# One tile and the samples take all experts densely after the last wave; seven tiles stay gathered

## The chip, the cores and the metric

The kernel runs on one core of a Trainium2 chip, in Bass, with one instruction stream for each engine: PE (TensorE), DVE (VectorE), ACT (ScalarE), POOL (GpSimd) and SP (SyncE, which here only issues DMAs). Streams meet at semaphores. The metric is the device time of one execution in microseconds, the median over runs.

## The reference

One step of a one-layer encoder for 1024 prompt rows and 32 sample rows of width 1024, all in float32:

- RMSNorm, then one projection to the queries, keys and values of two attentions of 8 heads each (one with forgetting, one stick-breaking) and two gates.
- The gated outputs of both attentions go through an output matrix and are added to the input: this is `h`.
- PEER: `n2 = RMSNorm(h)`. For each of 8 heads a query picks the 16 best of 128 keys in two halves, then the 16 best of the 256 sums; each is one of 128 x 128 = 16384 experts. Expert e is a row `u[e]` and a row `v[e]` of 1024 numbers. The output is

```
out = h + sum over the 128 picks of  g * gelu(u[e] . n2) * v[e]
```

with g the softmax of the scores in each head. So each row of the input uses 128 experts, its own.

## The kernel before, in words

**Tiles and waves.** The 1024 prompt rows that give outputs are tiles 0 to 7 of 128 rows; tile 8 is the 32 samples (with the 16 meta rows in the projection). `WAVES` (L55) puts two tiles in a wave: 0 and 1, 2 and 3, 4 and 5, 6 and 7, and tile 8 alone in wave 4. A wave has up to three stages: `project` (only waves 0 to 2, three tiles each), `attend` (32 units of one head, one tile and one kind of attention; 16 in wave 4) and `merge` (output projection, norm, queries, picks). `merge` ends with `pick_experts` (L1448), which writes the 128 expert numbers of each row to `rows_u` and the gates to `gw`, and raises `named`.

**Gathered experts.** For slot k of a tile, POOL's `gather` (L693) fetches with one indirect DMA the 128 rows `[u | v]` that the 128 rows of the tile picked in their k-th place: 128 x 8 KB = 1.05 MB into one of 10 buffers `uv`. A lot is four slots. `dot` (L1360) on DVE multiplies u with the normed row `nr` and sums; `gelus` (L1105) on ACT; `weigh` (L1368) on DVE multiplies by the gates. Then each slot's weighted v is added, either on DVE into `held` (L1388), or on PE: ACT makes a diagonal matrix (`diagonals`, L1094) and `background` (L783) adds by two matmuls into PSUM `pv`. `ON_VECTOR` (L123) says how many of a lot's four sums are DVE's, by the kind of step that the lot stands beside. `close` (L1391) adds `pv` to `held`, which began as `h`; POOL stores it.

**Order.** All orders are written out by `Plan` (L193). A tile has 32 lots. The lots of the two tiles of wave g - 1 are spread by the weights `SHARE` (L119) over the steps of wave g: 64 in each of waves 1 to 3 (18 in project, 23 in attend, 23 in merge for waves 1 and 2; 32 and 32 for wave 3), 48 in wave 4 (18 and 30). Each engine takes the lots of a step, in its own stream, between the step's own instructions. `LEFT = 16` lots of tile 7 and 8 lots of the samples stand after wave 4 (L256). The samples' 32 rows x 128 slots are packed into 128 partitions x 32 slots by SP (`pack_samples`, L575), and folded by one matmul at the end (`fold`, L800).

**Loads.** SP issues weights in chunks of 1 MB through a ring of four (`load_chunk`, L560), the keys and values of a pair of heads (`load_pair`, L527), and others, each behind its waits. The `arena` of 22640 words a partition is cut anew for each stage (L346 to L404); three normed rows `nr`, the packed samples and `sel` have room of their own.

Of the kernel before, what the change touches and what calls it, by code (L numbers as in the profile page):

```python
# [24 lines left out]
P = 128  # L25
# [7 lines left out]
NS = 32  # L33
# [64 lines left out]
class Chain:  # L98
# [5 lines left out]
    def __call__(self, ins):  # L104
# [17 lines left out]
LEFT = 16  # L122
ON_VECTOR = {"project": 4, "y": 4, "h": 4, "outputs": 2, "merged": 2, "norm": 2, "turned": 2, "queries": 2, "halves": 0, "experts": 0,  # L123
             "samples": 1}
# [68 lines left out]
class Plan:  # L193


    def __init__(self):
# [46 lines left out]
        for g in range(1, len(WAVES)):  # L243
# [3 lines left out]
            first = self.tiles[g - 1][0] * LOTS  # L247
            count = self.tiles[g][0] * LOTS - first - (0 if g < len(WAVES) - 1 else LEFT)
# [7 lines left out]
        self.rest = range(SAMPLES * LOTS - LEFT, ALL_SLOTS // LOT)  # L256
# [23 lines left out]
ALL_SLOTS = (TILES - 1) * NK + NK // 4  # L280


def tile_of(k):
    return min(k // NK, SAMPLES)


def slots_to(t):

    return (t + 1) * NK if t < SAMPLES else ALL_SLOTS


def stream(nc, io, dram, keep, consts):
# [5 lines left out]
    ident, ident_b, masks, iota16 = consts["ident"], consts["ident_b"], consts["masks"], consts["iota16"]  # L298
# [4 lines left out]
    with ExitStack() as ctx:  # L303
# [3 lines left out]
        nr = [sb(f"nr{i}", [P, D]) for i in range(3)]  # L307
# [11 lines left out]
        rows_pk = sb("rows_pk", [P, NK // 4], U32)  # L319
        gw_pk = sb("gw_pk", [P, NK // 4])  # L320
        sel = sb("sel", [P, NS])
# [43 lines left out]
        mt = carve(KD, 2 * P)  # L365
# [38 lines left out]
        assert at[0] <= ARENA - D  # L404

# [54 lines left out]
        packed, sel_made, folded, cleared = sem("packed"), sem("sel_made"), sem("folded"), sem("cleared")  # L460
        closed, ended = sem("closed"), sem("ended")
# [3 lines left out]
        def normed_row(t):  # L465

            return nr[t % 3]

        def slot_index(k):
            t, j = tile_of(k), k - tile_of(k) * NK  # L470
            return rows_u[:, t % 4, j:j + 1] if t != SAMPLES else rows_pk[:, j:j + 1]

        def lot_gates(b):
            t, j = tile_of(b * LOT), b * LOT - tile_of(b * LOT) * NK
            return gw[:, t % 4, j:j + LOT] if t != SAMPLES else gw_pk[:, j:j + LOT]
# [47 lines left out]
        with nc.Block() as block:  # L523

            @block.sync
            def _(sp):
# [48 lines left out]
                def pack_samples():  # L575

                    t = SAMPLES
                    sp.wait_ge(named, t + 1)
                    sp.wait_ge(dotted, slots_to(t - 3))
                    for i in range(4):  # L580
                        part, cols = slice(i * NS, (i + 1) * NS), slice(i * NS, (i + 1) * NS)
                        sp.dma_start(rows_pk[part, :], rows_u[0:NS, t % 4, cols]).then_inc(packed, 16)
                        sp.dma_start(gw_pk[part, :], gw[0:NS, t % 4, cols]).then_inc(packed, 16)
                        if i:
                            sp.dma_start(nr[t % 3][part, :], nr[t % 3][0:NS, :]).then_inc(packed, 16)

# [66 lines left out]

                for g, tiles in enumerate(plan.tiles):
# [27 lines left out]
                    for ti, t in enumerate(tiles):  # L682
                        r = query_rows(t)
                        sp.wait_ge(h_added, 2 * tiles[0] + len(tiles) + ti + 1)
                        sp.dma_start(dram["h"][first_row(t):first_row(t) + r, :], xh[ti][0:r]).then_inc(h_stored, 16)
                    for c in range(8 + NW, CHUNKS):
                        load_chunk(g, c)
                    sp.wait_ge(h_stored, 16 * (tiles[-1] + 1))
                pack_samples()

            @block.gpsimd
            def _(pool):
# [11 lines left out]
                def store_tile(t):  # L704
                    r = query_rows(t)
                    pool.wait_ge(ended, t + 1)
                    at = t * P
                    dst = io["y_p"][at:at + P, :] if t != SAMPLES else io["y_s"]
                    pool.dma_start(dst, held[t % 2][0:r]).then_inc(y_stored, 16)

                def load_tile(t):

                    r = query_rows(t)
                    pool.wait_ge(h_stored, 16 * (plan.tiles[[t in x for x in plan.tiles].index(True)][-1] + 1))
                    if t >= 2:
                        pool.wait_ge(y_stored, 16 * (t - 1))
                    if t == SAMPLES:
                        nc.gpsimd.memset(held[t % 2][:], 0.0).then_inc(cleared, 1)
                        pool.wait_ge(cleared, 1)
                    pool.dma_start(held[t % 2][0:r], dram["h"][first_row(t):first_row(t) + r, :]).then_inc(h_in, 16)  # L720

                for k in range(slots):
                    t, j = tile_of(k), k - tile_of(k) * NK
                    if j == 0:
                        if t != SAMPLES:
                            pool.wait_ge(named, t + 1)
                        else:
                            pool.wait_ge(packed, 16 * 11)
# [4 lines left out]
                store_tile(TILES - 1)  # L733
                pool.wait_ge(y_stored, 16 * TILES)

            @block.tensor
            def _(pe):
# [62 lines left out]
                def fold():  # L800

                    pe.wait_ge(sel_made, 1)
                    pe.wait_ge(closed, 1)
                    for c in range(2):
                        mm = nc.tensor.matmul(pv[0:NS, c * BANK:(c + 1) * BANK], sel[:], held[SAMPLES % 2][:, c * BANK:(c + 1) * BANK],
                                              start=True, stop=True)
                    mm.then_inc(folded, 1)
# [19 lines left out]
                def merge(g):  # L827
# [59 lines left out]
                    def turn_normed():  # L887
                        for ti, t in enumerate(tiles):
# [4 lines left out]
                            for f in range(KD):  # L893
                                mm = nc.tensor.transpose(pturn[:, f, 0:r], nr[t % 3][0:r, f * P:(f + 1) * P], ident[0:r, 0:r])
# [136 lines left out]
                for b in plan.rest:  # L1031
                    background(b - 1)
                background(plan.rest[-1])
                fold()

            @block.scalar
            def _(act):
# [104 lines left out]
                def merge(g):  # L1142
# [15 lines left out]
                    def norm():  # L1158
                        for ti, t in enumerate(tiles):
                            r = query_rows(t)  # L1160
                            act.wait_ge(h_added, 2 * tiles[0] + len(tiles) + ti + 1)
                            if t >= 3:
                                act.wait_ge(dotted, slots_to(t - 3))
                            row = nr[t % 3][0:r]
# [143 lines left out]

                for g in range(len(WAVES)):
# [4 lines left out]
                for b in plan.rest:  # L1314
                    diagonals(b - 1)
                    gelus(b)
                diagonals(plan.rest[-1])

            @block.vector
            def _(dve):  # L1320
# [39 lines left out]
                def dot(b):  # L1360
                    row = normed_row(tile_of(b * LOT))
# [29 lines left out]
                def close(t):  # L1391

                    dve.wait_ge(summed, dve_slots[slots_to(t)])
                    dve.wait_ge(valued, pe_slots[slots_to(t)])
                    ins = nc.vector.tensor_tensor(held[t % 2][:], held[t % 2][:], pv[:], ALU.add)
                    if t == SAMPLES:
                        ins.then_inc(closed, 1)
                        dve.wait_ge(folded, 1)
                        ins = nc.vector.tensor_copy(held[t % 2][0:NS], pv[0:NS])
                    ins.then_inc(ended, 1)  # L1400
# [47 lines left out]
                def pick_experts(t, ti, part):  # L1448
# [3 lines left out]
                    if part == 0:  # L1452
                        if t:
# [5 lines left out]
                    elif part in (1, 2):  # L1459
                        heads = range(4 * part - 4, 4 * part)  # L1460
                        top16([sc[0:r, h] for h in heads], [cand[0:r, h] for h in heads],
# [281 lines left out]
```

## Time and profile before

| | us |
|---|---|
| median of 3 runs | 4226.0 (4222.43 to 4232.14) |
| span of the profiled execution | 4221.9 |
| PE busy with matmuls | 3201.1 (76%) |
| DVE busy | 2854.8 (68%) |
| ACT busy | 1198.4 (28%) |
| POOL busy | 1367.6 (32%) |
| moved by DMA | 1367.21 MB, 324 GB/s over the span |

The profiled execution's span is its time from the first to the last instruction of the program; the time of a run is some 4 us longer. A share of busy time is an average over stages with different limits, so it is read by stage. In the windows below, the DMA share is the mean busy share of the 16 DMA engines.

### The profile page before, as it was taken

How to read it: one execution, taken by the hardware profiler on the slowest of the kernel's cores; microseconds unless marked ns; L12 is line 12 of the kernel's file. 1: busy time of each engine (PE TensorE's matmuls, PEld its weight loads, DVE VectorE, ACT ScalarE, POOL GpSimd, SP SyncE). 2: the span in 40 equal slices, each digit the busy share in tenths (PEclk: the TensorE clock that was granted, in tenths of full speed). 3: DMA queues.
4: the chain of work that ended last, by engine and by line, in shares of the span. 5: the costliest groups of instructions: out<-in, count | busy, mean ns of one | idle time of the engine just before them, and what ended most of it. 6: DMA issues, size and time to landing. Idle time of an engine off the chain costs nothing.

```text
span 4221.9 us, 32194 instructions
## 1 busy us (share of the span) xinstructions
PE 3201.1 (76%) x9766; PEld 1661.7 (39%) x9766; DVE 2854.8 (68%) x5552; ACT 1198.4 (28%) x2584; POOL 1367.6 (32%) x1086
## 2 busy tenths in 40 slices
PE   6989918869887677859887759997586677768565
PEld 3345613325445333425454424554262233334222
DVE  2012285778767966768766978886889767467865
ACT  1223102126521112126631116664111245111100
POOL 0000011444433322433333324443434333434463
PEclk9976959878888878978888878998798788878777
DMA  3422346999999958998989888999999888999997
GB/s 122 138 69 102 113 174 229 401 401 384 382 401 380 369 198 304 410 373 353 345 359 392 316 301 347 379 386 383 380 398 364 302 333 339 400 418 384 383 419 324
DMA packets 296027, 1367.21 MB, mean 324 GB/s; under 512 B 36056, under 2 KB 96624, under 8 KB 149392
## 3 DMA queue, kind: packets, MB, share of 16 engines
q0 software_dynamic: 154464, 1116.02, 66.1%
q1 hardware_dynamic: 110480, 222.78, 14.8%
q10 hardware_dynamic: 30912, 26.35, 1.9%
q8 instruction: 81, 1.33, 0.1%
q14 instruction: 90, 0.74, 0.0%
HBM read 1329.52 MB, written 35.10 MB: 323 GB/s over the span
## 4 chain that ended last, share of the span: by engine, by line
DVE 22%; DMA 12%; PE 11%; ACT 5%; issue 5%; SPq 2%; POOL 1%; ACTq 0%; DVEq 0%; POOLq 0%
DVE uv L1365 10%; DMA uv<-expert_uv,rows_u 8%; PE pv L796 5%; DVE held L1388 2%; SPq L537 2%; DVE arena L1356 1%; PE pb L906 1%; DMA uv<-expert_uv,rows_pk 1%; DMA arena<-scratch_gates 1%; POOL uv L699 1%; PE pb L854 1%; PE pb L749 1%; ACT L1140 1%; PE pb L879 1%; DVE arena L1426 1%
## 5 line engine op out<-in xcount | busy, mean ns | idle before, releaser
L699 POOL DMA_INDIRECT uv<-expert_uv,rows_u x1024 | 1311.7, 1281 | 2203.1 <-PE pv L796 1225.8
L796 PE MATMUL pv<-uv,diag 128*128 128x512 f32 x2344 | 1263.8, 696 | 404.2 <-ACT diag L1102 329.5
L1365 DVE CUSTOM_DVE_ANT_0 uv<-uv,nr 128x1024 f32<-128x1024 f32 x1056 | 1240.8, 1220 | 195.5 <-DMA uv<-expert_uv,rows_u 160.9
L796 PEld LDWEIGHTS pv<-uv,diag 128*128 128x128 f32 x2344 | 511.4, 226 | 1062.0 <-issue 984.0
L965 PE MATMUL pb<-arena 128*128 128x512 f32 (+1 forms) x1440 | 651.9, 611 | 35.5 <-ACT arena L1249 35.5
L1388 DVE SCALAR_TENSOR_TENSOR held<-uv,wgt,held 128x1024 f32<-128x1024 f32 x470 | 603.9, 1285 | 16.6 <-DVE wgt L1376 0.3
L1109 ACT ACTIVATE gel<-dots 128x4 f32<-128x4 f32 x264 | 54.2, 205 | 1878.3 <-DVE dots L1365 1810.2
L965 PEld LDWEIGHTS pb<-arena 128*128 128x128 f32 (+1 forms) x1440 | 266.6, 189 | 398.4 <-issue 357.5
L749 PE MATMUL pb<-arena 64*128 64x512 f32 (+6 forms) x544 | 274.1, 621 | 166.2 <-DMA arena<-scratch_c_p 94.2
L778 PE MATMUL pb<-arena 128*128 128x64 f32 (+3 forms) x1728 | 248.7, 290 | 35.2 <-ACT o L1091 35.2
L778 PEld LDWEIGHTS pb<-arena 128*128 128x128 f32 (+3 forms) x1728 | 229.9, 197 | 102.1 <-issue 66.3
L906 PE MATMUL pb<-arena 128*128 128x256 f32 (+1 forms) x1280 | 261.3, 364 | 2.2 <-ACT arena L1175 2.2
L906 PEld LDWEIGHTS pb<-arena 128*128 128x128 f32 x1280 | 228.4, 195 | 42.1 <-issue 12.9
L1102 ACT ACTIVATE diag<-ident,wgt 128x128 f32<-128x128 f32 x586 | 196.4, 391 | 80.4 <-PE pv L796 54.5
L749 PEld LDWEIGHTS pb<-arena 64*128 64x128 f32 (+1 forms) x544 | 101.6, 218 | 284.7 <-issue 145.4
L1355 DVE SCALAR_TENSOR_TENSOR arena<-arena 128x144 f32<-128x144 f32 (+4 forms) x72 | 59.9, 832 | 215.9 <-ACT arena L1056 215.9
L720 POOL DMA_DIRECT2D held<-scratch_h x9 | 5.4, 603 | 578.1 <-DVEq L1486 577.8
L766 PE MATMUL pb<-ident,arena 128*128 128x128 f32 (+3 forms) x864 | 141.6, 299 | 59.5 <-ACT arena L1080 59.1
L1376 DVE TENSOR_TENSOR wgt<-gel,gw 128x4 f32<-128x4 f32 x256 | 41.8, 163 | 205.0 <-ACT gel L1109 205.0
L1347 DVE SCALAR_TENSOR_TENSOR arena<-arena,cq,pb 128x512 f32<-128x512 f32 (+5 forms) x136 | 70.9, 557 | 148.0 <-PE pb L753 86.5
L1109 ACT ACT_TABLE_LOAD x123 | 157.8, 1283 | 5.6 <-ACT arena L1249 3.5
L1080 ACT ACTIVATE arena<-pb 128x512 f32<-128x512 f32 (+2 forms) x224 | 93.5, 451 | 197.5 <-PE pb L766 196.7
(149 smaller groups left out, 2631.3 us busy)
## 6 DMA issues: line engine op xcount, KB each, us to landing
arena<-w_stream SPq DMA_DIRECT2D x80, 1024.0 KB, 9.3
arena<-w_main SPq DMA_DIRECT2D x60, 1024.0 KB, 9.5
uv<-expert_uv,rows_u POOLq DMA_INDIRECT x1024, 10.9
scratch_gates<-arena ACTq DMA_DIRECT2D x32, 256.0 KB, 9.7
arena<-scratch_gates SPq DMA_DIRECT2D x8, 1024.0 KB, 22.2
o<-x SPq DMA_DIRECT2D x14, 512.0 KB, 15.1
arena<-scratch_c_p SPq DMA_DIRECT2D x8, 520.0 KB, 8.2
arena<-x_t SPq DMA_DIRECT2D x8, 512.0 KB, 5.6
```

The source lines that it names most:

```text
L699: pool.indirect_dma_start(out=uv[k % NU][:].rearrange("p a n -> p (a n)"), out_offset=None, in_=io["expert_uv"][:, :], in_offset=bass.Indi ...
L749: mm = nc.tensor.matmul(pb[0:r, m % 3, 0:c1 - c0], qt[k][pair % 2][half, tj * P:tj * P + r], kt[k][pair % 2][half, c0:c1], start=True, sto ...
L766: mm = nc.tensor.transpose(pb[0:w, 3 + i % 2, j * P:j * P + r], prob[k][plan.kind_no[n] % 2][0:r, c0:c0 + w], ident[0:r, 0:r])
L778: mm = nc.tensor.matmul(po[0:r], probt[n % 2][0:w, slot, 0:r], vt[k][pair % 2][0:w, slot, hh * DH:(hh + 1) * DH], start=j == 0, stop=j == ...
L796: mm = nc.tensor.matmul(pv[:, c * BANK:(c + 1) * BANK], diag[n % ND][:], uv[k % NU][:, 1, c * BANK:(c + 1) * BANK], start=n == first, stop ...
L906: mm = nc.tensor.matmul(pb[:, 4 + h % 2, half * 2 * P:half * 2 * P + width], wring[n % NW][:, (f * 2 + half) * P:(f * 2 + half + 1) * P], ...
L965: mm = nc.tensor.matmul(pb[0:r, proj.bank(g, c, ti), :], x_turned(ti, half * 4 + f, r), w[:, f, :], start=half == 0 and f == 0, stop=half ...
L1080: ins = nc.scalar.activation(probt[n % 2][:, whole[0]:whole[-1] + 1, 0:r], src[:, 0:len(whole), 0:r], ACT.Copy)
L1102: nc.scalar.activation(diag[n % ND][:], ident[:], ACT.Copy, scale=wgt[b % 2][:, k % LOT:k % LOT + 1]).then_inc(diag_made, 1)
L1109: nc.scalar.activation(gel[b % 2][:], dots[b % 2][:], ACT.Gelu).then_inc(gelu, 1)
L1365: nc.vector.tensor_tensor_reduce(out=u, in0=u, in1=row[:], scale=1.0, scalar=0.0, op0=ALU.mult, op1=ALU.add, accum_out=dots[b % 2][:, k % ...
L1388: nc.vector.scalar_tensor_tensor(out=held[t % 2][:], in0=v, scalar=w[:, k % LOT:k % LOT + 1], in1=held[t % 2][:], op0=ALU.mult, op1=ALU.ad ...
```

## The change

**Constants.** Tiles 0 to 6 stay gathered (224 lots); tile 7 and the samples, `WD` = 160 columns, are dense. `BUDGET` gives each wave its number of lots; 40 more stand beside the dense stage, all four sums on DVE. The packing of the samples and the fold go.

```
-LEFT = 16
+GATHERED = 7
+DENSE = tuple(range(GATHERED, TILES))
+WD = P * (len(DENSE) - 1) + NS
+STRIP = 32
+STRIPS = WD // STRIP
+GROUP = 4
+GROUPS = WD // GROUP
+SUPER = 4
+SUPERS = NK // SUPER
+NUB = 4
+NWT = 3
+DLOTS = 40
+BUDGET = (0, 60, 58, 50, 16)
...
+             "samples": 1, "dense": 4}
...
+        for i in range(DLOTS):
+            b = self.before + i
+            self.kind_of[b] = "dense"
+            self.dots_in[i * NK // DLOTS] = b
+            self.sums_in[i * NK // DLOTS + 1] = b
```

**In the waves.** The normed rows are written into the space of the merged rows (`nrow`); SP stores those of gathered tiles to HBM (`n2`) and POOL loads them into `nr` (now two) at a tile's first gather. The turned normed rows of tile 7 and the samples are stored as `xd` (1024 x 160), and their picks and gates as `picks`.

```
+                            sp.wait_ge(nr_ready, t + 1)
+                            sp.dma_start(dram["n2"][first_row(t):first_row(t) + r, :], nrow[ti][0:r]).then_inc(n2_stored, 16)
...
+                            act.wait_ge(h_ready, 2 * (tiles[-1] + 1))
+                            row = nrow[ti][0:r]
```

**The gate table.** After wave 4 each dense row i gets a 128 x 128 matrix, entry (b, a) the sum of the gates of its picks of expert 128 a + b, as a product of two one-hot matrices. DVE makes them for four rows at a time (`hots`), PE multiplies (`table`), ACT copies out, SP stores five strips of 32 rows, 2.1 MB each.

```
+                    for j in range(GROUP):
+                        i = n * GROUP + j
+                        nc.vector.tensor_scalar(hot_row[n % 2][:, j, :], iota[:], et[:, 0, i:i + 1], et[:, 2, i:i + 1], ALU.is_equal, ALU.mult)
+                    nc.vector.tensor_tensor(hot_col[n % 2], et[:, 1, cols].unsqueeze(2).to_broadcast([P, GROUP, P]),
+                                            iota[:].unsqueeze(1).to_broadcast([P, GROUP, P]), ALU.is_equal).then_inc(hot_made, 1)
...
+                    for j in range(GROUP):
+                        mm = nc.tensor.matmul(pb[:, 3 + n % 3, j * P:(j + 1) * P], hot_col[n % 2][:, j, :], hot_row[n % 2][:, j, :],
                                               start=True, stop=True)
```

**The dense stage.** 128 blocks e of 128 experts. SP loads U turned (512 KB a block from a new input, ring of 4), V for four blocks at once (2 MB, ring of 2) and the table's part (328 KB for four blocks, in runs of 512 bytes, ring of 3). PE: scores of block e; for each super of four blocks, eight groups of four matmuls with V. Beside that DVE and ACT take a lot every 3.2 blocks.

```
+                    for k in range(KD):
+                        mm = nc.tensor.matmul(pb[:, e % 2, 0:WD], ub[e % NUB][:, k, :], xd[:, k, :], start=k == 0, stop=k == KD - 1)
...
+                    for b in range(SUPER):
+                        mm = nc.tensor.matmul(pb[:, 2 + n % 4, 0:WD].rearrange("p (g t) -> p g t", t=STRIP),
+                                              vb[s % 2][:, b, dc * P:(dc + 1) * P], wt[s % NWT][:, :, b, :], start=b == 0, stop=b == SUPER - 1)
...
+                    for e in range(NK):
+                        act.wait_ge(s_done, e + 1)
+                        if e >= 2:
+                            act.wait_ge(w_ready, e - 1)
+                        nc.scalar.activation(gl[e % 2], pb[:, e % 2, 0:WD], ACT.Gelu).then_inc(s_gelu, 1)
+                        if e in plan.dots_in:
+                            gelus(plan.dots_in[e])
...
+                    for e in range(NK + SUPER):
+                        if e < NK:
+                            weigh_block(e)
+                        if e in plan.sums_in:
+                            weigh(plan.sums_in[e])
+                        if e in plan.dots_in:
+                            dot(plan.dots_in[e])
+                        if e >= SUPER:
+                            for dc in range(2 * (e % SUPER), 2 * (e % SUPER) + 2):
+                                add_block(e // SUPER - 1, dc)
```

`weigh_block` multiplies the GELU of a block's 160 columns with its gates; `add_block` adds a 128 x 160 group from PSUM to `acc`. SP's loads wait as follows: U of block e for the scores of e - 4, V for the values two supers back. At the end PE turns `acc` back (16 transposes), DVE adds `h`, SP stores.

## Rows read from the trace of the kernel before

**Rows 1.** Windows of the six stages: stretch, busy of each engine, clock, DMA share, GB/s
```profile
core 0: us, PE busy (x) PEld busy (x) DVE busy (x) ACT busy (x) POOL busy (x), PEclk, DMA share, GB/s
0.00:615.00 615.00, 470.76 (x1414) 249.31 (x1414) 181.72 (x612) 117.40 (x311) 13.41 (x22) 0.82 0.37 122
615.00:1518.00 903.00, 708.82 (x2078) 373.11 (x2078) 680.91 (x1316) 266.44 (x553) 321.22 (x251) 0.84 0.91 357
1518.00:2493.00 975.00, 759.91 (x2318) 411.36 (x2318) 720.91 (x1345) 299.38 (x611) 334.72 (x260) 0.84 0.87 338
2493.00:3301.00 808.00, 622.53 (x2120) 344.62 (x2120) 660.04 (x1229) 305.70 (x597) 322.18 (x256) 0.86 0.94 375
3301.00:3955.00 654.00, 477.50 (x1568) 219.76 (x1568) 434.73 (x786) 181.90 (x423) 240.24 (x200) 0.80 0.93 363
3955.00:4222.00 267.00, 161.60 (x268) 63.50 (x268) 176.53 (x269) 27.60 (x92) 135.82 (x98) 0.78 0.92 376
```

**Rows 2.** Windows: three project or attend without and with lots, merges, wave 4, rest
```profile
40.00:276.00 236.00, 222.02 (x538) 83.44 (x537) 24.26 (x58) 38.92 (x65) 0.00 (x0) 0.98 0.36 109
632.00:921.00 289.00, 226.74 (x537) 101.73 (x536) 200.44 (x291) 55.78 (x92) 101.56 (x72) 0.89 0.87 340
921.00:1194.00 273.00, 235.51 (x796) 127.48 (x796) 218.76 (x352) 160.34 (x349) 110.80 (x91) 0.81 0.96 378
1861.00:2173.00 312.00, 271.63 (x1004) 159.09 (x1004) 246.05 (x362) 189.90 (x395) 113.08 (x91) 0.82 0.87 338
2521.00:2919.00 398.00, 356.15 (x1352) 198.91 (x1352) 333.55 (x465) 253.11 (x465) 164.34 (x132) 0.88 0.93 366
391.00:615.00 224.00, 133.28 (x497) 90.60 (x496) 118.60 (x440) 19.39 (x28) 11.39 (x11) 0.78 0.48 176
1194.00:1518.00 324.00, 236.64 (x700) 133.94 (x700) 257.85 (x658) 45.71 (x103) 108.87 (x88) 0.85 0.93 370
2173.00:2493.00 320.00, 236.95 (x700) 134.46 (x700) 256.03 (x656) 45.95 (x104) 109.47 (x88) 0.85 0.88 345
2919.00:3301.00 382.00, 259.27 (x754) 142.75 (x752) 312.37 (x744) 49.62 (x125) 151.47 (x119) 0.86 0.95 383
3301.00:3600.00 299.00, 219.67 (x848) 98.54 (x849) 202.62 (x285) 135.65 (x289) 98.26 (x83) 0.77 0.86 322
3600.00:3955.00 355.00, 257.83 (x723) 121.22 (x721) 232.11 (x501) 46.25 (x135) 141.99 (x117) 0.82 0.98 397
3955.00:4142.00 187.00, 111.50 (x184) 44.00 (x184) 129.73 (x202) 20.92 (x70) 105.11 (x75) 0.77 1.01 411
```

**Rows 3.** DMA queues on the page; packets of the stretch 3955 to 4142
```profile
q0 software_dynamic: 154464, 1116.02, 66.1%
q1 hardware_dynamic: 110480, 222.78, 14.8%
...
DMA packets 11010, 76.78 MB, mean 411 GB/s; under 512 B 1580, under 2 KB 1580, under 8 KB 1708
```

**Rows 4.** Waits from 3955 to 4142: who waited, total us, times, longest
```profile
DVE uv L1365 <- DMA uv<-expert_uv,rows_u: 44.0, 39, 2.1
POOL uv L699 <- DVE held L1388: 43.6, 17, 6.1
POOL uv L699 <- PE pv L796: 24.1, 25, 1.9
```

**Rows 5.** Groups of instructions on DVE by form: busy, mean ns, idle before
```profile
L1365 DVE CUSTOM_DVE_ANT_0 uv<-uv,nr 128x1024 f32<-128x1024 f32 x1056 | 1240.8, 1220 | 195.5 <-DMA uv<-expert_uv,rows_u 160.9 <-DMA uv<-expert_uv,rows_pk 27.8 <-DVE arena L1433 4.8
L1388 DVE SCALAR_TENSOR_TENSOR held<-uv,wgt,held 128x1024 f32<-128x1024 f32 x470 | 603.9, 1285 | 16.6 <-DVE wgt L1376 0.3
...
L1569 DVE TENSOR_TENSOR arena<-arena 128x512 f32<-128x512 f32 x16 | 11.1, 693 | 0.6
...
L1347 DVE SCALAR_TENSOR_TENSOR arena<-arena,cq,pb 128x144 f32<-128x144 f32 x16 | 5.6, 352 | 75.4 <-PE pb L753 75.4
...
L1483 DVE TENSOR_TENSOR gw<-arena 128x128 f32<-128x128 f32 x8 | 2.3, 292 | 0.3
```

**Rows 6.** Timeline of PE from 475 us: start, us, line, shape, count
```profile
474.55 12.79 PE L906 MATMUL pb<-arena 128*128 128x256 f32 x55
487.18 1.05 PE L919 MATMUL pb<-skt,arena 128*128 128x128 f32 x8
```

More of the change, by code:

```diff
@@ L246, in __init__ @@
             steps += [(("merge", g, s), name[0], SHARE[name[0]]) for s, name in enumerate(merge_steps(self.tiles[g]))]
-            first = self.tiles[g - 1][0] * LOTS
-            count = self.tiles[g][0] * LOTS - first - (0 if g < len(WAVES) - 1 else LEFT)
+            first = sum(BUDGET[:g])
+            count = BUDGET[g]
+            assert first + count <= self.tiles[g][0] * LOTS
             total, done = sum(w for _, _, w in steps), 0
@@ L255, in __init__ @@
                     self.kind_of[b] = kind if g < len(WAVES) - 1 else "samples"
-        self.rest = range(SAMPLES * LOTS - LEFT, ALL_SLOTS // LOT)
+        self.before = sum(BUDGET)
+        assert self.before + DLOTS == ALL_SLOTS // LOT
+        self.dots_in, self.sums_in = {}, {}
+        for i in range(DLOTS):
[3 more added lines that the diff above has]
+            self.sums_in[i * NK // DLOTS + 1] = b
     def on_dve(self, k):
@@ L306, in stream @@
         uv = [sb(f"uv{i}", [P, 2, D]) for i in range(NU)]
[L307 removed]
+        nr = [sb(f"nr{i}", [P, D]) for i in range(2)]
         held = [sb(f"held{i}", [P, D]) for i in range(2)]
@@ L364, in stream @@
         ot = carve(KD, 2 * P)
-        mt = carve(KD, 2 * P)
+        mt_flat = carve(KD * 2 * P)
+        mt = mt_flat.rearrange("p (k n) -> p k n", k=KD)
+        nrow = [mt_flat[:, i * D:(i + 1) * D] for i in range(2)]
         top = [carve(2, HEADS, TOPK) for _ in range(2)]
@@ L1030, in _ @@
                     merge(g)
[L1031 to L1034, printed above, removed]
+                dense()
             @block.scalar
@@ L1307, in project, with dense @@
                         behind(("project", g, c))
+                def dense():
+                    diagonals(plan.before - 1)
+                    act.wait_ge(pk_turned, 1)
+                    for c in range(3):
+                        nc.scalar.activation(et[:, c, :], pb[:, c, 0:WD], ACT.Copy).then_inc(et_out, 1)
+                    for n in range(GROUPS):
+                        i, j = n // (STRIP // GROUP), n % (STRIP // GROUP)
+                        act.wait_ge(tab_made, n + 1)
+                        if j == 0 and i >= 2:
+                            act.wait_ge(strip_stored[i % 2], 16 * (i // 2))
+                        nc.scalar.activation(strip[i % 2][:, :, j * GROUP:(j + 1) * GROUP],
+                                             pb[:, 3 + n % 3, :].rearrange("p (t e) -> p e t", t=GROUP), ACT.Copy).then_inc(tab_out, 1)
+                    for e in range(NK):
+                        act.wait_ge(s_done, e + 1)
+                        if e >= 2:
+                            act.wait_ge(w_ready, e - 1)
+                        nc.scalar.activation(gl[e % 2], pb[:, e % 2, 0:WD], ACT.Gelu).then_inc(s_gelu, 1)
+                        if e in plan.dots_in:
+                            gelus(plan.dots_in[e])
                 for g in range(len(WAVES)):
@@ L1313, in _ @@
                     merge(g)
[L1314 to L1317, printed above, removed]
+                dense()
             @block.vector
@@ L1654, in constants @@
+                dense()
 def constants(nc, consts):
```

296 lines of the change are left out of this document (226 added, 70 removed).

## The prediction

> **What bounds the kernel now.** I read the stages first, as windows of the trace: the stage without lots, four waves, and the lots left over [rows 1]. After the first 615 us the 16 DMA engines are busy 0.87 to 0.94 of every stage, while PE and DVE are each busy 0.60 to 0.82 of it: no compute engine is full anywhere. The windows inside the waves [rows 2] show where the engines leave DMA time unused: 0.87 and 0.88 in attend and merge of wave 2, against 0.98 in the merge of wave 4. The last stage has nothing but lots. In its full stretch the gathers fill the queue, 411 GB/s at a share of 1.01 [rows 2, 3], and DVE waits 44 us for them in 39 places while POOL waits little for its ring [rows 4]. There a lot of four gathers (4 x 1.05 MB) costs 4.19 MB / 411 GB/s = **10.2 us**, whatever the engines do. So bytes set the last stage, and bytes together with chains of small dependent steps set the waves.
>
> **Bytes of the change.** Tile 7 and the samples made 128 + 32 = 160 gathers of 1.05 MB: 168 MB go. The dense stage reads U and V of all 16384 experts once, 2 x 67 MB = 134 MB, writes the gate table (5 strips x 2.1 MB = 10.5 MB) and reads it again. That is 155 MB. Storing and reloading the normed rows adds 7 MB. The bytes are the same within 6 MB of 1367 MB. No time can come from traffic, only from using DMA more evenly, so the question is where the change leaves DMA idle.
>
> **Wave 0**: 615 us, taken unchanged. The normed rows now lie in the merged rows' space, and the store of them is issued by SP ahead of chunks 12 to 15, whose ring waits for queries anyway. ACT's norm waits for both h halves, 1 or 2 us. Cover: the query matmuls. Without it two stores of 512 KB would cost some 3 us a wave. The wait on ring rows of a tile three back goes. I set these edits at zero.
>
> **Waves 1 to 3** lose 4, 6 and 14 lots (64 each to 60, 58, 50). The plan spreads them: project 18 to 17 in waves 1 and 2; attend 23 to 22, 23 to 21, 32 to 25; merge 23 to 21, 23 to 20, 32 to 25. What is a lot worth there? The merges of waves 2 and 3 do the same own work, with 23 and 32 lots, in 320 and 382 us [rows 2]: 62 / 9 = 6.9, and with wave 1's 324 averaged in, **6.7 us** a lot. Attend grows by 39 us from wave 1 to 2 with the longer keys, at 23 lots both; a further 39 leaves 398 - 351 = 47 us for 9 lots, **5.2 us**. Projection without lots takes 236 us and with 18 takes 289: **2.9 us**. So wave 1 saves 2.9 + 5.2 + 13.4 = 22, wave 2 saves 2.9 + 10.4 + 20.1 = 33, wave 3 saves 7 x 5.2 + 7 x 6.7 = 83; together 138 us, and 2686 becomes 2548. Bounds: 24 lots at 2.9 (70 us) and at the full DMA price of 10.2 (245 us). I keep to the middle because these prices are differences of the very stages.
>
> **Wave 4** goes from 48 lots to 16 (attend 18 to 6, merge 30 to 10). At 10.2 each it would fall by 326 to 328; at 5.2 and 6.7 by 62 + 134 to 458. From below: the merge of wave 0 takes 224 us for two full tiles without lots; one tile of 32 rows halves most of it, about 120; with 10 lots at 6.7 that is 187, and I take 200. Attend was 299; 12 lots at something near 9 leave 185. Its own chain of 16 units over 1072 keys and the four loads of the cache stay. Together **385 us**, a gain of 269.
>
> **Table stage, new.** The picks come back by DMA and are turned, copied and split: about 10 us. Each of 40 groups needs on DVE four 128x128 operations (at most 0.29 each) and one of 128x512 (0.69) [rows 5]: up to 1.85 us, 74 in all; I take 68, as scalar operands on one input may be cheaper. PE (four 128x128 in about 0.5 us [rows 6]) and ACT follow inside. Then the last strip is stored and the first weights come, 12 us. **90 us**, bounds 75 to 130. The gather ring fills its 10 slots early in it and DMA then idles: this is the stage that pays nothing back but 10 gathers.
>
> **Dense stage, new.** DMA: 150 gathers, 157 MB at 411 GB/s = 383 us; U and V, 132 MB after the four blocks loaded early. Plain loads ran at 222.78 MB in 14.8% of 4222 us, 356 GB/s, small pieces included [rows 3]; between that and 411 I take 385: 343 us. The table's 10.5 MB in 512-byte runs, at 356: 29 us. Sum 755; at a use of 0.95 (between the merges' 0.88 to 0.98 and the rest's 1.01) **790 us**, bounds 730 and 900. Beside it DVE: 40 lots with all four sums on DVE, 4 x (1.22 + 1.29) [rows 5] = 10 us each, 400; 128 blocks of a weighing and two additions of 160 columns, about 0.33 + 2 x 0.36 (from the 128x128 and the 128x144 operation [rows 5]), 134. DVE 534 us. PE: 16 matmuls of 160 columns a block; 55 of 256 columns take 12.79 us [rows 6], 0.233 each, so 0.145 for 160: 2.3 us a block, 297 us, or about twice that at half clock. ACT: one GELU of 160 columns a block and one of four a lot, under 80 us, hidden. All lie below 790, so DMA ends last. DVE's order puts the next block's weighing behind a lot's dots, and PE may run only two blocks ahead; I count that in the 0.95. The rings of U (4 blocks) and V (2 times 4 blocks) let SP's loads run ahead meanwhile.
>
> The rule that speaks hardest against the change: the Trainium skill, "DMA: Bandwidth & Descriptors", Specifications, puts HBM traffic of one core at about 358 GB/s. By that the dense stage's 300 MB would take 838 us. Here the trace disagrees, 411 GB/s in one core's stage, and I use the trace.
>
> **Tail**: eight last value groups and their additions, 16 transposes, two additions of 1024 columns, the store: **15 us**. The old tail, closing, folding and storing, was as long.
>
> **Sum**: 615 + 2548 + 385 + 90 + 790 + 15 = 4443 us of span, against 4222: 221 longer. Before, the profiled span and the median of the runs (4226.0) differ by 4 us, so I forecast **4447, rounded 4445 us**. In words: 24 lots leave the waves at 6 us each and 32 leave wave 4 at 8, and 16 more lots than before stand in a last stage that pays 10.2 for every one, plus 390 us for 134 MB of experts, plus a stage in which DMA idles.
>
> **Rivals.** *A, DMA sets the waves too.* If a lot removed from a wave gives back its full share of the wave, not the marginal 5 to 7, the waves shrink more. Wave 3 is 808 / 64 = 12.6 us a lot and its DMA share is 0.94, which speaks for it; wave 2's 0.87 and the 62 us for 9 lots speak against. At 12.6, 24 lots give 302, wave 4 falls to its floor near 330, and with a dense stage at 411 GB/s throughout (730) the span is 615 + 2384 + 330 + 85 + 730 + 15 = 4159: **4163 us, faster**. The turning point: with 10.2 a lot in waves 1 to 3 (2441), 328 in wave 4 and 725 in the dense stage, the sum is 4209 + 4. Chance 0.11; a landing near that point, no change, 0.04.
>
> *B, the dense stage is bound by its order.* DVE waits for a gathered row with the next weighing behind it; PE then lacks ready weights, frees no U block, SP stops, and the two queues take turns rather than overlap. For it: DVE in lots and blocks is already 534 of 790 and PE at half clock near 590; in wave 2 DMA falls to 0.87 by such chains. Against: 10 ring slots and 2 supers of V. At a use of 0.80 the stage takes 755 / 0.80 = 944 us: **4600 us**. Chance 0.20.
>
> *C, wave 4 does not shrink*, since its chain of units, cache loads and picks sets it: 458 us and the rest as forecast: **4520**. Chance 0.15. The forecast itself: 0.50.
>
> **Numbers.** A measurement of this kernel tells 0.2% (8 us) from no change; its runs lie within 10 us. The range runs from 4230, just on the near side of rival A, to 4630, past B; 2 in 10 are left out. Faster 0.11, same 0.04, slower 0.85.
>
> **What would show it.** The last stage should be 780 to 800 us with DMA at 0.95 or more, DVE waiting for gathers, PE about a third busy. Between wave 4's end and the first dense block 90 us with DMA near zero. Waves 1 to 3 should take 880, 940 and 725 us and wave 4 385. I am wrong by rival A if waves 1 to 3 together are below 2450, by B if the dense stage is over 870 with DMA below 0.88, and by C if wave 4 is over 440. A dense stage clearly under 730 us would mean that DMA moves plain rows faster than any row here shows.

## The result and the profile after

The changed kernel takes **4431.43 us** (4428.14 to 4438.49 in 4 runs) against 4224.22 us before: a ratio of **1.0491**, 95% interval 1.0475 to 1.0507. The forecast was 4445 us, slower. The profiled execution has a span of 4426.1 us, 204 us above the 4221.9 of before.

Windows of the changed kernel, cut where the last tile of each wave is named (columns as in [rows 1]): wave 0, waves 1 to 4, table stage, dense stage, tail.

```profile
core 0: us, PE busy (x) PEld busy (x) DVE busy (x) ACT busy (x) POOL busy (x), PEclk, DMA share, GB/s
0.00:615.00 615.00, 470.72 (x1414) 249.27 (x1414) 181.35 (x611) 117.44 (x310) 13.52 (x23) 0.82 0.37 125
615.00:1497.00 882.00, 689.92 (x2049) 365.50 (x2050) 663.44 (x1287) 261.75 (x541) 306.24 (x238) 0.84 0.89 351
1497.00:2420.00 923.00, 738.59 (x2261) 401.75 (x2260) 679.30 (x1280) 290.33 (x587) 309.52 (x238) 0.84 0.85 332
2420.00:3153.00 733.00, 594.49 (x2011) 337.70 (x2010) 571.14 (x1087) 279.55 (x543) 262.25 (x206) 0.83 0.87 340
3153.00:3529.00 376.00, 289.48 (x1171) 152.21 (x1169) 215.98 (x442) 112.82 (x267) 83.43 (x67) 0.73 0.72 262
3529.00:3624.00 95.00, 63.41 (x386) 50.66 (x386) 71.73 (x212) 26.08 (x48) 3.75 (x4) 0.91 0.53 210
3624.00:4402.00 778.00, 584.34 (x3976) 579.36 (x3977) 490.55 (x894) 42.49 (x167) 184.77 (x153) 0.87 0.98 387
4402.00:4426.00 24.00, 11.94 (x90) 11.34 (x88) 5.55 (x12) 0.00 (x0) 0.57 (x1) 0.83 0.13 50
```
The kernel before, cut at the same landmarks (the last name of each wave), waves 1 to 4 and the lots alone. The cuts of [rows 1] lay a few microseconds earlier.

```profile
615.00:1527.00 912.00, 716.64 (x2093) 376.51 (x2094) 689.30 (x1326) 267.92 (x558) 324.83 (x254) 0.84 0.91 357
1527.00:2503.00 976.00, 759.19 (x2321) 410.92 (x2319) 721.82 (x1345) 299.38 (x611) 336.32 (x261) 0.84 0.87 338
2503.00:3322.00 819.00, 631.99 (x2132) 348.54 (x2133) 671.03 (x1240) 309.51 (x602) 326.76 (x259) 0.86 0.94 374
3322.00:3950.00 628.00, 460.94 (x1541) 212.89 (x1539) 409.62 (x755) 176.60 (x411) 229.48 (x192) 0.80 0.93 363
3950.00:4222.00 272.00, 161.60 (x268) 63.50 (x268) 181.34 (x276) 27.60 (x92) 136.80 (x99) 0.78 0.93 377
```
These windows show where the 204 us come from. Wave 0 is unchanged. Waves 1 to 3 fall by 30, 53 and 86 us (169 for 24 lots), wave 4 by 252 (32 lots). That is 421. The 272 us of lots alone give way to 95 + 778 + 24 = 897, which is 625 more. 625 - 421 = 204. In the dense stage DMA is at 0.98 and 387 GB/s, PE at 0.75, DVE at 0.63. Waves 3 and 4 now use DMA less well than before (0.87 and 0.72, before 0.94 and 0.93), and the table stage uses half of it (0.53). Share times length gives, as an estimate from these windows, how long DMA is busy and idle: busy about 3510 us before and 3520 after, idle about 710 before and 905 after. So nearly all of the 204 us is idle DMA time, some 130 of it in waves 1 to 4, 45 in the table stage and 20 in the tail.

The page's DMA rows, of the changed kernel:

```profile
DMA packets 334346, 1363.83 MB, mean 308 GB/s; under 512 B 37608, under 2 KB 120160, under 8 KB 207520
...
q0 software_dynamic: 132048, 950.59, 53.9%
q1 hardware_dynamic: 171184, 384.34, 23.7%
```
1363.83 MB against 1367.21: the bytes hardly fell. The gathers' queue gave up 165 MB [rows 3], the plain queue took 162 more.

Waits from 3624 to 4402, changed kernel (who waited, total us, times, longest):

```profile
POOL uv L828 <- DVE held L1583: 600.0, 39, 86.4
...
PE pb L947 <- DMA arena<-expert_u_t: 188.5, 20, 19.7
```
POOL waits for free slots, and no wait of DVE for a gather is listed in this stage; in the page's groups DVE waits for them 22 us in the whole kernel, before 161 [rows 5]. What comes late is U: PE waits 189 us for it in 20 stretches. The chain of waits that ends last in this stage, by line, is loads of U and the matmuls (L947 and L958) that follow them:

```profile
by line: DMA arena<-expert_u_t 62.4%; PE pb L947 23.7%; PE pb L958 13.6%; SPq L726 0.5%; issue 0.1%
```

Groups of instructions from 3529 to 3624, changed kernel (busy, mean ns, idle before): the one-hot rows of the table stage.

```profile
L1853 DVE TENSOR_SCALAR arena<-iota,arena 128x128 f32<-128x128 f32 x160 | 44.5, 344 | 9.7 <-ACT arena L1488 9.1 <-PE pb L938 0.5
...
L1854 DVE TENSOR_TENSOR arena<-arena,iota 128x512 f32<-128x512 f32 x40 | 27.5, 688 | 0.0
```
The records of these two lines add up to 72 us; as each overlaps the next a little, they fill 66 us of the stage's 95, from 3544.5 to 3610.3.

### The profile page after: what moved, and what is told of

Same layout as the page of the kernel before. It is cut to its first block, busy times and chain, and to the rows that moved or that the text cites. A ratio compares the mean times of both kernels' runs of the same rounds, so it can differ in the third digit from the quotient of the medians.

```text
span 4426.1 us, 39881 instructions
## 1 busy us (share of the span) xinstructions
PE 3442.9 (78%) x13352; PEld 2147.8 (49%) x13352; DVE 2879.1 (65%) x5821; ACT 1130.5 (26%) x2463; POOL 1164.1 (26%) x928
## 2 busy tenths in 40 slices
DMA packets 334346, 1363.83 MB, mean 308 GB/s; under 512 B 37608, under 2 KB 120160, under 8 KB 207520
## 3 DMA queue, kind: packets, MB, share of 16 engines
q1 hardware_dynamic: 171184, 384.34, 23.7%
## 4 chain that ended last, share of the span: by engine, by line
PE 25%; DVE 16%; DMA 14%; ACT 4%; issue 3%; SPq 1%; ACTq 0%; POOL 0%; DVEq 0%
DMA arena<-expert_u_t 11%; DVE uv L1560 6%; PE pv L920 5%; PE pb L947 4%; PE pb L1085 3%; PE pb L958 3%; PE pb L1144 2%; PE pb L873 2%; PE pb L1058 2%; PE pb L902 2%; PE pb L1033 1%; DVE arena L1548 1%; DVE arena L1853 1%; DVE held L1583 1%; PE pb L890 1%
## 5 line engine op out<-in xcount | busy, mean ns | idle before, releaser
L828 POOL DMA_INDIRECT uv<-expert_uv,rows_u x896 | 1149.7, 1283 | 2620.3 <-DVE held L1583 1292.0
L1560 DVE CUSTOM_DVE_ANT_0 uv<-uv,nr 128x1024 f32<-128x1024 f32 x896 | 1044.5, 1219 | 27.8 <-DMA uv<-expert_uv,rows_u 22.2
L920 PE MATMUL pv<-uv,diag 128*128 128x512 f32 x1496 | 803.3, 694 | 217.8 <-ACT diag L1278 184.6
L1583 DVE SCALAR_TENSOR_TENSOR held<-uv,wgt,held 128x1024 f32<-128x1024 f32 x522 | 670.7, 1285 | 19.2 <-DVE wgt L1571 0.8
L920 PEld LDWEIGHTS pv<-uv,diag 128*128 128x128 f32 x1496 | 326.4, 227 | 621.6 <-issue 586.1
L947 PE MATMUL pb<-arena 128*128 128x160 f32 x2048 | 335.8, 322 | 199.3 <-DMA arena<-expert_u_t 188.5
L947 PEld LDWEIGHTS pb<-arena 128*128 128x128 f32 x2048 | 317.7, 208 | 204.6 <-DMA arena<-expert_u_t 193.4
L958 PE MATMUL pb<-arena 128*128 128x160 f32 x2048 | 302.8, 302 | 0.0
L958 PEld LDWEIGHTS pb<-arena 128*128 128x128 f32 x2048 | 290.4, 193 | 0.2 <-DVE arena L1871 0.2
L1085 PE MATMUL pb<-arena 128*128 128x256 f32 (+1 forms) x1280 | 276.3, 378 | 3.3 <-ACT arena L1350 3.3
L1085 PEld LDWEIGHTS pb<-arena 128*128 128x128 f32 x1280 | 241.4, 209 | 42.6 <-issue 11.2
L1862 DVE TENSOR_TENSOR arena<-arena 128x160 f32<-128x160 f32 x128 | 41.3, 324 | 277.4 <-ACT arena L1500 261.6
L1500 ACT ACTIVATE arena<-pb 128x160 f32<-128x160 f32 x128 | 38.1, 299 | 535.3 <-PE pb L947 535.3
L890 PE MATMUL pb<-ident,arena 128*128 128x128 f32 (+3 forms) x864 | 149.1, 312 | 28.4 <-ACT arena L1256 27.3
```

The lines of the kernel that those rows point to most:

```text
L828: pool.indirect_dma_start(out=uv[k % NU][:].rearrange("p a n -> p (a n)"), out_offset=None, in_=io["expert_uv"][:, :], in_offset=bass.Indi ...
L890: mm = nc.tensor.transpose(pb[0:w, 3 + i % 2, j * P:j * P + r], prob[k][plan.kind_no[n] % 2][0:r, c0:c0 + w], ident[0:r, 0:r])
L920: mm = nc.tensor.matmul(pv[:, c * BANK:(c + 1) * BANK], diag[n % ND][:], uv[k % NU][:, 1, c * BANK:(c + 1) * BANK], start=n == first, stop ...
L947: mm = nc.tensor.matmul(pb[:, e % 2, 0:WD], ub[e % NUB][:, k, :], xd[:, k, :], start=k == 0, stop=k == KD - 1)
L958: mm = nc.tensor.matmul(pb[:, 2 + n % 4, 0:WD].rearrange("p (g t) -> p g t", t=STRIP), vb[s % 2][:, b, dc * P:(dc + 1) * P], wt[s % NWT][: ...
L1085: mm = nc.tensor.matmul(pb[:, 4 + h % 2, half * 2 * P:half * 2 * P + width], wring[n % NW][:, (f * 2 + half) * P:(f * 2 + half + 1) * P], ...
```

## The experiments

All kernels below are the changed one with one edit, unless said otherwise, and times are medians against the kernel before on the same chip.

### Lots back into waves 1 to 3

```
-DLOTS = 40
-BUDGET = (0, 60, 58, 50, 16)
+DLOTS = 16
+BUDGET = (0, 64, 64, 64, 16)
```

> Of the 40 lots beside the dense stage 24 go back to waves 1 to 3 (64 each), 16 stay. Theory (dense stage set by bytes, 10.2 us a lot; waves 1 to 3 at 169 us for 24 lots, 7.1 each, as the two profiles show): dense stage 778 to 533, waves +169, device time about 4355. Rival A (a lot in a wave costs its full 12.6 us): waves +302, about 4488. Rival B (dense stage set by the order of its instructions): the stage falls by less than 120, time 4480 or more.

Measured 4388.8 us, ratio 1.0394 (1.0373 to 1.0415), 34 us above the theory. Its windows for wave 4 and the dense stage:

```profile
3325.00:3706.00 381.00, 291.98 (x1170) 153.75 (x1168) 217.14 (x442) 113.01 (x267) 84.53 (x68) 0.71 0.72 262
3800.00:4358.00 558.00, 545.78 (x3972) 544.05 (x3973) 267.06 (x580) 39.94 (x143) 65.67 (x54) 0.98 0.93 357
```
Waves 1 to 3 take 172 us more (they end at 3325 rather than 3153), 7.2 us a lot, as the theory had it and far from rival A's 12.6. The dense stage falls by 220 rather than 245, and PE is now busy 546 of 558 us. Rivals A and B both fall, and a new limit shows.

### No lot beside the dense stage

```
+DLOTS = 0
+BUDGET = (0, 64, 64, 64, 32)
```

> No lot beside the dense stage; waves 64, 64, 64, 32. Theory: dense stage near 385 us (145 MB at about 385 GB/s is 377; PE alone needs 297), waves 1 to 3 +169, wave 4 +16 x 7.9 = 126, device time about 4333. Rival A: waves +302 and wave 4 +202, about 4540. Rival B: a dense stage that its chain holds at 500 us or more.

Measured 4485.8 us, ratio 1.0626 (1.0602 to 1.0651), 153 us above the theory. Windows of wave 4 and of the dense stage:

```profile
3326.00:3807.00 481.00, 374.46 (x1364) 179.84 (x1362) 315.69 (x606) 148.03 (x343) 156.80 (x126) 0.78 0.86 335
3901.00:4455.00 554.00, 539.83 (x3960) 539.84 (x3961) 120.54 (x374) 38.21 (x126) 0.00 (x0) 0.98 0.72 258
```
The dense stage is 554 us, not 385, with no lot in it. DMA has room (0.72), DVE is busy 121 us and ACT 38, PE 540. The timeline of PE there (start, us, line, shape, count), and the chain of waits from 3950 to 4400 by line:

```profile
4101.73 2.23 PEld L958 LDWEIGHTS pb<-arena 128*128 128x128 f32 x16
4101.86 2.34 PE L958 MATMUL pb<-arena 128*128 128x160 f32 x16
...
4103.90 2.23 PEld L947 LDWEIGHTS pb<-arena 128*128 128x128 f32 x16
4104.03 2.33 PE L947 MATMUL pb<-arena 128*128 128x160 f32 x16
```
```profile
by line: PE pb L958 50.2%; PE pb L947 49.8%
```
The chain is PE alone. A block has 8 matmuls with U and 8 with V, but each group shows x16: a float32 matmul of this kernel stands in the trace as two records, here 0.136 us each. So a block is 32 records, 4.34 us, 555 us in all. The prediction had taken the 55 records of [rows 6] for 55 matmuls. Rival B's number (500 or more) came out, by a mechanism that it did not name: not the order of waits but PE's plain work.

### Half of the scores, to test that reading

```
-                    for k in range(KD):
+                    for k in range(KD // 2):
...
```

on top of the kernel without dense lots (the last of the four matmuls now closes the sum).

> The run without lots beside the dense stage (e2), with the scores summed over only the first 4 of 8 parts of the 1024 columns of U (so the scores are half sums; all bytes are still loaded). In e2 the stage took 554 us with PE busy 540 and DMA at 0.72: each 160-column matmul shows as two records of about 0.136 us, so 32 records a block are 4.34 us. New theory (PE sets the stage where fewer than about 17 lots stand beside it): 24 records a block, 3.25 us, the stage falls by 25% to about 417 us, device time about 4350. Rival (loads of 512 KB and 2 MB from one queue cannot go faster than 258 GB/s): the stage stays above 520, time above 4450.

Measured 4355.7 us (ratio 1.0309, 1.0283 to 1.0334). The dense stage's window:

```profile
3913.00:4335.00 422.00, 406.77 (x2967) 405.80 (x2968) 120.19 (x373) 38.24 (x126) 0.00 (x0) 0.98 0.91 337
```
422 us (forecast 417) and DMA at 0.91, with all bytes still loaded: without lots PE's records set the stage, and the plain queue can do 337 GB/s at least.

### U loaded once

```
-                        if e + NUB < NK:
-                            load_u(e + NUB)
...
-                    pe.wait_ge(u_in[e % NUB], 16 * (e // NUB + 1))
+                    pe.wait_ge(u_in[e % NUB], 16)
```

> Only the first four blocks of U are loaded, and all later blocks use those (the scores of blocks 4 to 127 are of the wrong experts' U); 65 MB less. Theory (bytes): dense stage falls by about 65 MB / 0.4 = 160 us to about 620, device time about 4270. Rival B (order): it stays within 30 us of 778. In the trace the waits of PE for U (190 us) must go; if another wait takes their place, that names what is late next.

Measured 4283.6 us (ratio 1.0143, 1.0116 to 1.0170). Window of the dense stage, and what PE waits for in it:

```profile
3632.00:4259.00 627.00, 561.01 (x3970) 557.96 (x3971) 489.42 (x893) 42.77 (x167) 183.80 (x153) 0.95 0.96 377
```
```profile
PE pb L956 <- DMA arena<-expert_uv: 59.6, 11, 10.2
```
65 MB less take 151 us off the stage, forecast 160. This is what the bytes would give, and rival B's number (within 30 us of 778) is excluded. By itself the run doesn't tell bytes from a late load, since it takes away both; that DMA is busy 0.98 of the changed kernel's stage, and the kernel with another order on SP below, speak for the bytes. The wait for U is gone; PE now waits 60 us for V, and its own work (561 of 627) is next.

### The kernel before with 24 more lots at its end

```
-LEFT = 16
+LEFT = 40
```

> The kernel before with 24 more lots taken out of wave 4 and put into the stretch of lots alone (LEFT 40). Theory: the last stretch grows by 24 x 10.2 = 245 us and wave 4 shrinks by 24 x 7.9 = 190, so 55 us slower than before, about 4279. Rival A (a lot in wave 4 costs its full 13.6 us): 4224 + 245 - 326, about 4143.

Measured 4270.0 us (ratio 1.0111, 1.0089 to 1.0134). Windows of wave 4 and of the lots alone:

```profile
3322.00:3759.00 437.00, 320.95 (x1265) 159.53 (x1263) 267.55 (x525) 130.09 (x305) 125.57 (x99) 0.77 0.79 298
3759.00:4270.00 511.00, 296.99 (x496) 117.41 (x496) 341.06 (x518) 51.61 (x172) 267.77 (x192) 0.78 0.96 391
```
Wave 4 falls from 628 to 437, 8.0 us a lot; the last stretch grows from 272 to 511, 10.0 a lot. The theory had 4279, 9 us more than measured; rival A's 4143 is excluded. This is the core of the change without anything dense in it: a lot that leaves a wave gives back less than it costs alone.

### Wave 4 without lots

```
+DLOTS = 56
+BUDGET = (0, 60, 58, 50, 0)
```

> Wave 4 without any lot, 56 beside the dense stage. Theory: wave 4 from 376 to about 250 us (its merge near 120, attend near 115, start 15), dense stage 16 x 10.2 = 163 longer, device time about 4468. Rival C (its own chain sets wave 4): wave 4 stays at 350 or more, time about 4570.

Measured 4491.4 us (ratio 1.0630, 1.0607 to 1.0653). Windows of attend, merge and the dense stage:

```profile
3149.00:3304.00 155.00, 121.68 (x602) 65.15 (x600) 66.86 (x73) 69.07 (x170) 2.74 (x2) 0.52 0.30 90
3304.00:3456.00 152.00, 108.26 (x391) 73.24 (x390) 58.43 (x218) 9.48 (x22) 5.63 (x4) 0.63 0.40 140
3544.00:4467.00 923.00, 607.14 (x3984) 596.31 (x3984) 643.50 (x1100) 44.11 (x183) 281.79 (x217) 0.83 0.99 399
```
The time is 23 us above the theory. Wave 4 alone is 307 us, 155 + 152, not 250. So rival C had a grain of truth: the chain of small steps is long, and the 16 lots cost only (376 - 307) / 16 = 4.3 us each. The 16 more lots beside the dense stage cost 145 us, 9.1 each.

### Eight lots beside the table stage

```
+TLOTS = 8
-DLOTS = 40
+DLOTS = 32
...
+                    for n in range(GROUPS + 1):
+                        if n < GROUPS:
+                            hots(n)
+                        if n - 1 in plan.at_group:
+                            weigh(plan.at_group[n - 1])
+                        if n in plan.at_group:
+                            dot(plan.at_group[n])
```

(ACT's and PE's parts of a lot likewise, one to three groups later.)

> Eight of the 40 lots are moved from the dense stage into the table stage, one after every fifth group, with three of four sums on PE. Theory: they use DMA time that is idle there and cost DVE 8 x (4.6 + 1.5) = 49 us, while the dense stage falls by 8 x 10.2 = 82; device time 33 lower, about 4398. Rival (the table stage's 10 early gathers are all that it can hide, since a lot then waits for its own gathers): no change, 4431 within 10.

Measured 4392.7 us (ratio 1.0392, 1.0373 to 1.0411), 39 us below the changed kernel. Windows of the table stage and the dense stage:

```profile
3531.00:3690.00 159.00, 113.53 (x482) 80.22 (x482) 120.20 (x291) 33.80 (x80) 45.54 (x38) 0.81 0.88 338
3690.00:4367.00 677.00, 574.61 (x3971) 570.22 (x3972) 415.10 (x790) 41.33 (x159) 143.54 (x119) 0.92 1.00 394
```
The table stage takes 64 us more (forecast 49) and the dense stage 101 less (forecast 82). DMA goes from 0.53 to 0.88 in the table stage. Filling a stage that leaves DMA idle paid here, where a lot gives back 101 / 8 = 13 us in the dense stage. At 64 / 8 = 8 us a lot it promises nothing against the 7 us in waves 1 to 3; the two edits together were not run.

### V and the table's parts issued by ACT, and the order on SP

```
+                        s = (e - 8) // SUPER
+                        if e >= 8 and e % SUPER == 0:
...
+                                act.wait_ge(v_done, KD * (s + 1))
+                                act.dma_start(vb[s % 2], ...
```

> The loads of V and of the table's parts are issued by ACT rather than by SP, so that no U load stands behind them or their waits. Theory (DMA at 0.98 sets the dense stage): the 190 us in which PE waits for U only move to another load or stay, time 4431 within 15. Rival (SP's single order sets it, a U load stands behind a 2 MB load of V): the stage falls by 40 us or more, time 4390 or less.

Measured 4477.4 us (ratio 1.0594, 1.0575 to 1.0613), 46 us slower than the changed kernel, which neither had. Window of the dense stage, and what PE waits for in it:

```profile
3618.00:4456.00 838.00, 587.80 (x3971) 583.35 (x3972) 491.06 (x893) 43.85 (x167) 184.70 (x153) 0.84 0.92 360
```
```profile
PE pb L952 <- DMA arena<-expert_uv: 238.9, 15, 22.3
```
PE now waits 239 us for V rather than 189 for U, and DMA falls to 0.92. The timeline of ACT shows one possible reason: the issue stands behind a lot's GELU, for which ACT waited 5 us.

```profile
4017.03 0.20 ACT L1279 ACTIVATE gel<-dots 128x4 f32<-128x4 f32 x1 [5.04 <-DVE dots L1565]
4017.03 0.37 ACTq L1501 DMA_DIRECT2D arena<-scratch_table  x1
4017.44 0.54 ACTq L1506 DMA_DIRECT2D arena<-expert_uv  x1
```
The second kernel keeps the issue on SP and moves it behind one more U load:

```
-                        s = (e - 7) // SUPER
-                        if e >= 7 and e % SUPER == 3:
+                        s = (e - 8) // SUPER
+                        if e >= 8 and e % SUPER == 0:
```

> SP issues the loads of V and of the table's parts one block later than in the changed kernel, behind one more U load. It tells apart why their issue by ACT cost 46 us. If lateness was it (ACT issued them one block later too): the dense stage takes 20 to 50 us more, time 4450 to 4480. If the queue was it (ACT's queue gets its turn more rarely than SP's): time 4431 within 10.

Measured 4420.0 us (4407.4 to 4425.7; ratio 1.0457, 1.0434 to 1.0480). Dense stage, and PE's wait:

```profile
3625.00:4395.00 770.00, 578.79 (x3972) 574.13 (x3973) 491.08 (x893) 43.14 (x167) 184.66 (x153) 0.87 0.99 391
```
```profile
PE pb L958 <- DMA arena<-expert_uv: 179.1, 15, 20.0
```
The order on SP costs nothing; the stage is 8 us shorter, and PE waits for V (179 us) where it waited for U (189). Who is late is interchangeable while DMA is at 0.98 or 0.99. Whether ACT's 46 us come from the later issue or from the way in which three queues share the engines was not settled: after the first four, V's loads left SP no later here than in the changed kernel, so lateness was not tested. A slower landing of V alone isn't it: the 2 MB loads took 27.9 us (median) from ACT and 27.3 here, 23.7 in the changed kernel.

### Tile 6 dense as well

```
-GATHERED = 7
+GATHERED = 6
-DLOTS = 40
-BUDGET = (0, 60, 58, 50, 16)
+DLOTS = 56
+BUDGET = (0, 48, 48, 40, 0)
```

(and the table stage's buffers laid over `acc` and `wt`, for room.)

> Tile 6 is made dense as well: 288 columns, 192 lots, of them 48, 48, 40, 0 in the waves and 56 beside the dense stage. It moves 117 MB less than the changed kernel (128 gathers of 1.05 MB less, 17 MB more of table). New theory: PE's price for a dense row ends this. 32 records a block of 288 columns at about 0.243 us (160 columns take 0.136) are 7.8 us, 995 us for the stage; waves 810, 850, 680 and 307, table stage 147, tail 30, wave 0 615: 4434 us, no gain on 4431. Rival (bytes are what counts, 117 MB at 360 GB/s is 325 us): about 4110, faster than both kernels.

Measured 4437.2 us (ratio 1.0508, 1.0483 to 1.0532); 4434 was expected, 4110 by bytes. Windows of the table stage and the dense stage, and the two groups of dense matmuls:

```profile
3272.00:3415.00 143.00, 97.88 (x629) 81.56 (x630) 117.55 (x360) 45.72 (x77) 0.00 (x0) 0.93 0.45 182
3415.00:4408.00 993.00, 969.31 (x3978) 758.35 (x3977) 700.31 (x1103) 63.43 (x183) 261.14 (x217) 0.99 0.97 379
```
```profile
L951 PE MATMUL pb<-arena 128*128 128x288 f32 x2048 | 522.0, 409 | 24.4 <-DMA arena<-expert_u_t 19.1 <-ACT arena L1504 4.6 <-issue 0.7
L962 PE MATMUL pb<-arena 128*128 128x288 f32 x2048 | 516.9, 406 | 0.0
```
The chain of waits from 3450 to 4400, by line:

```profile
by line: PE pb L951 50.2%; PE pb L962 49.9%
```
PE is busy 969 of 993 us, and the chain is PE alone, though DMA is at 0.97 too. The dense stage costs PE 555 / 160 = 3.5 us a row, and 993 / 288 = 3.4; a gathered row costs DMA 32 x 10.2 / 128 = 2.6 us. More dense rows replace DMA time by more PE time. The comparison with 4431 mixes two edits, since wave 4 also lost its 16 lots. Against the kernel that, but for the buffers, differs in tile 6 alone (wave 4 without lots, 56 beside the dense stage, 4491.4 us) tile 6 dense gains 54 us: waves 1 to 3 end 192 us earlier for 32 lots less, and what stands behind wave 4 takes 1168 us rather than 1035. PE's 969 us bound this stage from below: fewer lots beside it could take at most 24 us off, and each would cost some 4 us or more in a wave.

### The mix that the prices point to

```
+DLOTS = 18
+BUDGET = (0, 62, 62, 58, 24)
```

> The mix that the prices found so far point to: 62, 62, 58 and 24 lots in the waves, 18 beside the dense stage, whose floor by PE (555 us) leaves DMA for some 17 lots. Against the run with 64, 64, 64, 16 and 16: 10 lots out of waves 1 to 3 at 7 us are -70, 8 into wave 4 at 5 to 6 are +44, 2 beside the dense stage 0 to +20: about 4370. Rival (prices too flat to matter): within 10 us of 4389.

Measured 4396.6 us (4385.3 to 4406.1; ratio 1.0416, 1.0399 to 1.0433): the theory's 4370 is missed by 27 us, and the rival (within 10 us of 4389) came true. Windows of wave 4 and the dense stage:

```profile
3262.00:3691.00 429.00, 324.76 (x1264) 162.52 (x1262) 266.23 (x523) 130.44 (x305) 127.75 (x100) 0.77 0.81 307
3786.00:4355.00 569.00, 549.50 (x3948) 547.46 (x3949) 283.64 (x603) 39.77 (x144) 75.31 (x62) 0.97 0.94 363
```
In the profiled executions waves 1 to 3 gave back 61 us for 10 lots (forecast 70), wave 4 took 48 more for 8 (forecast 44), and the stages behind it 15 more for 2 (forecast 0 to 20): the parts cancel. The optimum is flat: 16 or 18 lots, about what DMA carries beside PE's 555 us. No version here comes below 4224 us, and none of the prices points to one.

## Why the prediction was right, point by point

Each step beside what the trace shows, in us:

| | forecast | measured |
|---|---|---|
| wave 0 | 615 | 615 |
| waves 1 to 3, gain for 24 lots | 138 | 169 |
| wave 4 | 385 | 376 |
| table stage | 90 | 95 |
| dense stage | 790 | 778 |
| tail | 15 | 24 |
| span | 4443 | 4426 |

That the span came within 17 us is in part luck. Waves 1 to 3 were to take 2548 us and took 2538: their gain was 31 us larger than forecast, but the forecast took it off 2686 us, where the same stages cut at the names take 2707. In wave 4 a gain of 269 from 654 stood against 252 from 628. And PE's time in the dense stage, forecast at half of what it is, stayed hidden behind DMA.

**Waves 1 to 3.** 5.8 us a lot were expected, 7.0 came; the other way round it is 7.2 (first experiment). The price from differences between stages was the right kind of number, somewhat low; why, no run shows. Rival A's 12.6 is a mean and no margin; the changed kernel (7.0), the first experiment (7.2) and the kernel before with LEFT 40 (8.0 against a mean of 13.6 in wave 4) speak against it.

**Wave 4.** Attend took 181 us and merge 195, forecast 185 and 200, by two errors that cancel: its own chain is 307 (the merge 152, where halves of wave 0's had given 120), and the 16 lots cost 4.3 each, not 7 to 9. The price rises with the number. In variants of the changed kernel wave 4 takes 307 us with 0 lots, 376 with 16 and 481 with 32, so 4.3 and then 6.6 us a lot. In the kernel before it takes 437 with 24 and 628 with 48, 8.0 a lot. Across the two kernels, 32 to 48 lots is 9.2 a lot, close to the 10.0 of DMA alone.

**Table stage.** 68 us were expected for the groups, 66 came (the one-hot rows' lines start at 3544.5 and end at 3610.3); they began 15 us into the stage rather than 10; filling the last strip, storing it and loading the first part took the 13 us after it, as expected. DMA was not near zero, as the prediction had it, but at 0.53: the plain queue (the strips and the first loads of the dense stage) moves 15 MB in it, the gathers only 5.

**Dense stage.** The bytes, 387 GB/s at 0.98, gave 778 (the forecast's own sum, 755 / 0.95, is 795, written as 790); U loaded once agrees with them. **PE's term was mis-sized**: "0.233 each, so 0.145 for 160: 2.3 us a block, 297 us". It is 4.34 a block, 555 us, as a matmul shows as two records; PE is busy 0.75 of the stage, not a third. The "twice that at half clock" comes near this number for another reason: the granted clock was 0.98 where a record took 0.136 us. With 40 lots it stays hidden under 778; with 16 or none it is the stage. DVE's 534 us were measured as 491. The sign "DVE waiting for gathers" did not come: POOL waited for DVE, and PE for U. [rows 4] already showed POOL waiting 43.6 + 24.1 = 68 us of 187 for its slots, more than DVE's 44 for gathers, where the prediction read "little".

**Rivals.** B fell for the changed kernel (778 us, DMA at 0.98), though waits for U of up to 20 us exist; with another order on SP they moved to V and the stage stayed within 8 us, so they look like the form in which a full DMA shows. C fell too (376 us in wave 4, its sign was over 440). The limit of about 358 GB/s per core that the Trainium skill gives ("DMA: Bandwidth & Descriptors", Specifications), half of what it gives for the memory that two cores share, does not bind in this case's traces of one core: 387 GB/s over 778 us, 399 over 923 us with 56 lots.

**Why it does not pay**, then: 160 gathers (168 MB) were replaced by 155 MB and 555 us of PE, so DMA is busy as long as before; 24 lots left the waves at 7 us and 32 left wave 4 at 8, while 40 stand beside the dense stage, where the first 16 are nearly free (558 us against 554) and the others cost 9; and 95 us of table stage leave half of DMA idle. What was lost is DMA's time: some 195 us more of it are idle.

## What to carry to other kernels

Before replacing gathers by a pass over everything, count bytes, and the other engine's time for each row: here equal bytes, and 3.5 us of PE against 2.6 us of DMA. Price moved work by differences between stages that do the same own work with more or less of it, never by a stage's mean, and expect that price to rise towards the bound engine's as the stage fills. Count an instruction's records in the trace against the loop in the code before using the duration of one.

## What the runs showed that I had not expected

A float32 matmul is two records (2048 of U's line for 128 x 8 matmuls), each 0.136 us for 160 columns. The load that came late (U, then V when the order was changed) was always one of the plain queue, while the gathers' queue kept its 10 slots full: POOL waited 600 us for DVE to free one. And issuing V from ACT, behind a lot's GELU, cost 46 us, with DMA at 0.92; the cause is open.
